# Output projection and MLP written out straight, with operand buffers of their own per block, GpSimd idle there, and VectorE in the order of TensorE's products

## The edit

`mlp` is written anew around the same products; the other stages are the same. The number of matmuls with weights stays at 1728 per block.

- No hardware loop: all five blocks and 16 groups are written out.
- Weights of `up` and of the projection come in columns of 128 (0.5 MB per load) with two raw buffers and three of high and low parts (`UB`). The low part moves from GpSimd to VectorE (`cols_lo`); GpSimd has no work.
- `mix_hi`, `mix_lo` and `h_hi`, `h_lo` are separate. The next block's `mix` is loaded in two halves and split during groups 3 to 6 (dilated heads) and 10 to 13 (differential heads); its head norm runs in groups 8 to 12 on one matmul with ones per head.
- The norm before the MLP: `up` takes `h * gain` unscaled, each chunk split as soon as the projection gives it. ScalarE squares the chunks, VectorE adds the squares up (`add_square`), one matmul with ones sums over the partitions (`sum_squares`, between the two up columns of group 0), and VectorE forms `per_token` = 1 / (mean square + eps), by which `split_u` multiplies the squared ReLU.
- ScalarE now squares the ReLU (`relus`) and rounds it (`u_cast`); VectorE keeps the multiplication by `per_token` and the low part (`u_rest`).
- The final norm is per tile of 104 tokens after the transposing back: ScalarE squares with an accumulated sum (`y_square`) and takes the root of one column, VectorE scales by root and gain row (`finish`). One tile each at the ends of groups 1 to 4 of the next block; the last block's four tiles at the end, in eight PSUM banks. Stores go through SyncE's queue.
- `x` is loaded in pieces of two chunks into two buffers. The bank of `down` is chosen by a running count.

```diff
-    GC = 256
-    NF = GC // P
+    NF = 2
+    OG, UG = KC, FF // (NF * P)
+    CG = OG + UG * NF
...
-    DB = 3
+    UB, DB = 3, 3
+    XB = 2
+    MIX_AT, HEAD_AT, X_AT = 3, 8, 12
...
-        up_raw = [sb(f"d_up_raw{i}", [P, KC, GC]) for i in range(2)]
-        up_hi = [sb(f"d_up_hi{i}", [P, KC, GC], F32R) for i in range(2)]
-        up_lo = [sb(f"d_up_lo{i}", [P, KC, GC], F32R) for i in range(2)]
+        up_raw = [sb(f"d_up_raw{i}", [P, KC, P]) for i in range(2)]
+        up_hi = [sb(f"d_up_hi{i}", [P, KC, P], F32R) for i in range(UB)]
+        up_lo = [sb(f"d_up_lo{i}", [P, KC, P], F32R) for i in range(UB)]
-        a_hi = sb("d_a_hi", [P, KC, W], F32R)
-        a_lo = sb("d_a_lo", [P, KC, W], F32R)
+        mix_hi, mix_lo = sb("d_mix_hi", [P, KC, W], F32R), sb("d_mix_lo", [P, KC, W], F32R)
+        h_hi, h_lo = sb("d_h_hi", [P, KC, W], F32R), sb("d_h_lo", [P, KC, W], F32R)
-        mix = sb("d_mix", [P, KC, W])
+        mix = sb("d_mix", [P, NP, W])
-        x_in = sb("d_x", [TT, TB, D])
+        x_in = [sb(f"d_x{i}", [TT, TB, XB * P]) for i in range(2)]
-        root = sb("d_root", [P, 2, W])
+        squares = sb("d_squares", [P, W])
+        per_token = sb("d_per_token", [P, W])
+        root = squares
+        own_sum = sb("d_own_sum", [TT, 2, 4])
+        gain_last = sb("d_gain_last", [P, D])
...
-        def groups(eng, step):
-
-            with eng.Fori(0, (UG - 4) // 2) as q:
-                for i in range(2):
-                    step(q * 2 + (2 + i), i)
...
+                def load_cols(n):
+                    if n >= NB * CG:
+                        return
+                    wait(sp, up_lo_ready, n - 1)
+                    b, s = n // CG, n % CG
+                    name, g = ("w_out", s) if s < OG else ("w_up", s - OG)
+                    src = io[name].rearrange("(c p) n -> p c n", p=P)[:, :, g * P:(g + 1) * P]
+                    sp.dma_start(up_raw[n % 2][:], src).then_inc(up_in[n % 2], 16)
...
-            @block.gpsimd
-            def _(pool):
-
-                with pool.Fori(0, NB * SG // 2) as q:
-                    for i in range(2):
-                        pool.wait_ge(up_hi_ready, q * 2 + (i + 1))
-                        pool.sem_inc(pool_gate, 1)
-                        nc.gpsimd.tensor_tensor(up_lo[i][:], up_raw[i][:], up_hi[i][:].bitcast(F32),
-                                                ALU.subtract).then_inc(up_lo_ready, 1)
...
+                def sum_squares(b):
+                    pe.wait_ge(sq_added, (b + 1) * (KC - 1))
+                    pe.wait_ge(head_rooted, (b + 1) * NH)
+                    nc.tensor.matmul(s_ps[:, 0:W], ones[:], squares[:], start=True, stop=True).then_inc(summed, 1)
...
+                    for g in range(UG + 1):
+                        if g < UG:
+                            up(b, g, 0)
+                            if g == 0:
+                                sum_squares(b)
+                            up(b, g, 1)
+
+                        def between(c):
+                            if b and g <= TB and c in (1, 3):
+                                t, half = g - 1, c // 2
+                                if half == 0:
+                                    pe.wait_ge(d_used, b * UG * KC)
+                                    pe.wait_ge(x_copied, (b + 1) * KC)
+                                    wait(pe, y_ready, 2 * y_no(b - 1, t))
+                                turn_y(b - 1, t, half, t_ps[half])
+                            if b < LAST and HEAD_AT < g <= HEAD_AT + NH and c == 4:
+                                sum_head(b + 1, g - HEAD_AT - 1)
+
+                        if g:
+                            down(b, g - 1, between)
...
+                def h_cast(b, c):
+                    n = b * KC + c
+                    act.wait_ge(h_ready, n + 1)
+                    nc.scalar.copy(h_hi[:, c, :], h[:, c % 2, :]).then_inc(h_hi_ready, 1)
+                    if c >= 2:
+                        act.wait_ge(sq_added, b * (KC - 1) + c - 1 - (c == 2) * 0)
+                    else:
+                        act.wait_ge(head_summed, (b + 1) * NH)
+                    nc.scalar.activation(square[:, c % 2, :], y[b % 2][:, c, :], ACT.Square).then_inc(squared, 1)
...
+                def relus(b, g, f):
+                    n = u_no(b, g, f)
+                    act.wait_ge(u_full, up_no(b, g, f) + 1)
+                    wait(act, u_ready, n - 1)
+                    nc.scalar.activation(relu[:, f, :], u_ps[f][:, 0:W], ACT.Relu).then_inc(relued, 1)
+                    act.wait_ge(relued, n + 1)
+                    nc.scalar.activation(relu[:, f, :], relu[:, f, :], ACT.Square).then_inc(u_squared, 1)
...
+                        cols_hi(out_no(b, c) + 2)
+                        copy_x(b, c)
...
+                            h_cast(b, c - 1)
+                    for g in range(UG):
+                        cols_hi(up_no(b, g, 0) + 2)
+                        if g == 0:
+                            h_cast(b, KC - 1)
+                        rows_hi(b, g)
+                        relus(b, g, 0)
+                        cols_hi(up_no(b, g, 1) + 2)
+                        if b < LAST and MIX_AT <= g < MIX_AT + NP:
+                            mix_cast(b + 1, g - MIX_AT)
+                        if b < LAST and HEAD_AT + 2 <= g < HEAD_AT + 2 + NH:
+                            mix_cast(b + 1, NP + g - HEAD_AT - 2)
+                        u_cast(b, g, 0)
+                        relus(b, g, 1)
+                        if b < LAST and HEAD_AT <= g < HEAD_AT + NH:
+                            head_square(b + 1, g - HEAD_AT)
+                        u_cast(b, g, 1)
+                        if b and 1 <= g < 1 + TB:
+                            y_square(b - 1, g - 1, t_ps)
+                            y_root(b - 1, g - 1)
+                        if b < LAST and HEAD_AT < g <= HEAD_AT + NH:
+                            head_root(b + 1, g - HEAD_AT - 1)
...
+                def token_scale(b):
+                    dve.wait_ge(summed, b + 1)
+                    link(nc.vector.tensor_scalar(per_token[:], s_ps[:, 0:W], 1.0 / D, EPS, ALU.mult, ALU.add))
+                    nc.vector.reciprocal(per_token[:], per_token[:]).then_inc(scale_ready, 1)
+                    dve.wait_ge(scale_ready, b + 1)
...
+                def split_u(b, g, f):
+                    n = u_no(b, g, f)
+                    part = u[:, f, :]
+                    dve.wait_ge(u_squared, n + 1)
+                    if g == 0:
+                        dve.wait_ge(h_split, (b + 1) * KC)
+                    else:
+                        dve.wait_ge(u_split, n - NF + 1)
+                    nc.vector.tensor_tensor(part, relu[:, f, :], per_token[:], ALU.mult).then_inc(u_ready, 1)
...
+                        cols_lo(out_no(b, c) + 2)
+                        add_out(b, c)
                         if c:
+                            h_rest(b, c - 1)
+                            add_square(b, c - 1)
+                    h_rest(b, KC - 1)
+                    add_square(b, KC - 1)
+                    for g in range(UG + 1):
+                        if g < UG:
+                            cols_lo(up_no(b, g, 0) + 2)
+                            if g == 0:
+                                token_scale(b)
+                            rows_lo(b, g)
+                            cols_lo(up_no(b, g, 1) + 2)
+                            split_u(b, g, 0)
+                            u_rest(b, g, 0)
+                            if b < LAST:
+                                if MIX_AT <= g < MIX_AT + NP:
+                                    mix_rest(b + 1, g - MIX_AT)
+                                if HEAD_AT + 2 <= g < HEAD_AT + 2 + NH:
+                                    mix_rest(b + 1, NP + g - HEAD_AT - 2)
+                            split_u(b, g, 1)
                         for c in range(KC):
+                            if g:
+                                add(b, g - 1, c)
+                            if c == 0 and g < UG:
+                                u_rest(b, g, 1)
+                        if b and 1 <= g <= TB:
+                            finish(b - 1, g - 1, t_ps)
+                        if b < LAST and HEAD_AT + 1 <= g < HEAD_AT + 1 + NH:
+                            head(b + 1, g - HEAD_AT - 1)
+                for t in range(TB):
+                    finish(LAST, t, (t_ps, u_ps, d_ps, t_ps)[t])```

Three places in the order of instructions. First VectorE in one written-out MLP group of a block (`d_dps` are the banks of down). Before:

```order
L1683 TENSOR_TENSOR d_down_lo<-d_down_raw,d_down_hi 128x2048
L1691 TENSOR_TENSOR d_u<-d_relu 128x416
L1695 CAST d_u_hi<-d_u 128x416
L1697 TENSOR_TENSOR d_u_lo<-d_u,d_u_hi 128x416
L1691 TENSOR_TENSOR d_u<-d_relu 128x416
L1695 CAST d_u_hi<-d_u 128x416
L1697 TENSOR_TENSOR d_u_lo<-d_u,d_u_hi 128x416
L1703 TENSOR_TENSOR d_y<-d_y,d_dps 128x416 x8
```

626 lines of the change are left out of this document (275 added, 351 removed).

## The computation

```python
h = x + mix @ w_out                                   # mix: dilated heads | differential heads, the latter per-head RMSNorm
y = h + square(relu(rmsnorm(h, norm_mlp) @ w_up)) @ w_down
y = rmsnorm(y, final_norm)                            # D = 1024, D_FF = 4096, 2080 tokens
```

## Where the time went without the edit

| | |
|---|---|
| time, median of 3 runs | 4384.48 us (4372.32 to 4386.01) |
| the profiled execution | 4382.42 us, span 4380.9 us, mean granted TensorE clock 0.953 |
| busy share of the span | PE 90%, PEld (weight load) 74%, DVE (VectorE) 51%, ACT (ScalarE) 34%, POOL (GpSimd) 32% |
| `mlp` within the span | 2462.8 to 4380.9 us |
| time that the DMA packets took | 33.3% of 16 engines' span on SyncE's queue, 13.8% on GpSimd's |

### Profiler output for the unedited kernel

How to read it: one execution, slowest core, us unless ns; L and a number is a source line. 1 busy time by engine, 2 the same in 40 slices (tenths; PEclk the granted TensorE clock), 3 DMA queues, 4 the chain that set the end, 5 groups by cost and what they waited for, 6 DMA issues and landing times. The chain is left out here.

```text
span 4380.9 us, 74883 instructions
## 1 busy us (share of the span) xinstructions
PE 3951.0 (90%) x25216; PEld 3222.4 (74%) x25216; DVE 2240.0 (51%) x4678; ACT 1499.9 (34%) x2489; POOL 1380.5 (32%) x884
## 2 busy tenths in 40 slices
PE   7996997999999978888888699989989989998998
PEld 6884785767677744444445489979988988997997
DVE  4433443555588833444444445655556564555554
ACT  2221223666666622222223332232233223223222
POOL 0002002888755532333333222222221222222221
PEclk9998998999999988989889899999999999999999
DMA  5876744111111088999899643233333333332331
GB/s 192 267 233 224 244 145 162 59 59 59 59 61 59 13 303 319 348 338 343 326 337 351 207 136 117 96 108 131 115 105 116 115 106 119 129 115 77 112 115 64
DMA packets 382951, 721.09 MB, mean 165 GB/s; under 512 B 28666, under 2 KB 219130, under 8 KB 377275
## 3 DMA queue, kind: packets, MB, share of 16 engines
q1 hardware_dynamic: 331871, 489.98, 33.3%
q0 software_dynamic: 47488, 218.01, 13.8%
q10 hardware_dynamic: 3291, 9.38, 0.8%
HBM read 649.63 MB, written 134.48 MB: 179 GB/s over the span
## 5 line engine op out<-in xcount | busy, mean ns | idle before, releaser
L1386 POOL TENSOR_TENSOR d_up_lo<-d_up_raw,d_up_hi 128x2048 fp32r<-128x2048 f32 x100 | 460.1, 4601 | 1419.1 <-ACT d_up_hi L1523 1419.1
L546 POOL TENSOR_SCALAR b_w<-b_w,b_inv 128x128 f32<-128x128 f32 (+7 forms) x192 | 578.8, 3025 | 426.6 <-DVE b_inv L698 256.0
L1391 PE MATMUL d_ups<-d_a_hi,d_up_hi 128*128 128x416 f32 x1600 | 567.6, 355 | 16.4 <-DVE d_a_lo L1678 15.8
L1393 PE MATMUL d_ups<-d_a_hi,d_up_lo 128*128 128x416 f32 x1600 | 565.6, 354 | 0.0
L1392 PE MATMUL d_ups<-d_a_lo,d_up_hi 128*128 128x416 f32 x1600 | 560.2, 350 | 0.0
L1391 PE MATMUL d_dps<-d_u_hi,d_down_hi 128*128 128x416 f32 x1280 | 461.1, 360 | 57.9 <-DVE d_y L1703 56.1
L1703 DVE TENSOR_TENSOR d_y<-d_y,d_dps 128x416 f32<-128x416 f32 x640 | 367.8, 584 | 225.5 <-PE d_dps L1393 223.6
L843 POOL DMA_DIRECT2D c_v<-in_v_cache x512 | 275.2, 538 | 599.2 <-issue 599.2
L1393 PE MATMUL d_dps<-d_u_hi,d_down_lo 128*128 128x416 f32 x1280 | 458.2, 358 | 0.0
L1392 PE MATMUL d_dps<-d_u_lo,d_down_hi 128*128 128x416 f32 x1280 | 454.0, 355 | 0.0
L898 PE MATMUL c_turn<-ident,c_k 128*128 128x128 f32 x2304 | 367.9, 300 | 68.5 <-ACT c_kT L1025 30.7
(11 more groups left out here) (161 smaller groups left out, 6359.6 us busy)
## 6 DMA issues: line engine op xcount, KB each, us to landing
c_k<-in_k_cache SPq DMA_DIRECT2D x512, 256.0 KB, 7.0
c_v<-in_v_cache POOLq DMA_DIRECT2D x512, 256.0 KB, 5.8
d_down_raw<-in_w_down SPq DMA_DIRECT2D x80, 1024.0 KB, 5.0
d_up_raw<-in_w_up SPq DMA_DIRECT2D x80, 1024.0 KB, 7.2
out_ka_win<-in_ka_state POOLq DMA_DIRECT2D x8, 4064.0 KB, 15.8
out_va_win<-in_va_state POOLq DMA_DIRECT2D x8, 4064.0 KB, 27.5
d_up_raw<-in_w_out SPq DMA_DIRECT2D x20, 1024.0 KB, 7.3
a_x<-in_x_prompt SPq DMA_DIRECT2D x32, 512.0 KB, 4.9
```

The lines of the kernel that those rows point to most:

```text
L546: nc.gpsimd.tensor_scalar(row, row, inv[:, u % RB, m:m + 1], None, ALU.mult).then_inc(w_ready, 1)
L1386: nc.gpsimd.tensor_tensor(up_lo[i][:], up_raw[i][:], up_hi[i][:].bitcast(F32), ALU.subtract).then_inc(up_lo_ready, 1)
L1391: nc.tensor.matmul(dst, w_hi, x_hi, start=first, stop=False)
L1393: return nc.tensor.matmul(dst, w_lo, x_hi, start=False, stop=last)
```

## On the chip

Faster: a run takes 4.0% less time than it did.

The changed kernel takes 4204.1 us (median of 4 runs, 4192.8 to 4212.4) against 4378.9 for the kernel before: a ratio of 0.960, 95% interval 0.9576 to 0.9624. The profiled execution took 4212.4, its span is 4210.9.

A forecast was written before the change was run, and what follows sets the result against it. TensorE's weight products set a floor of 326.6 us per block; transposes, sums and waits made 343.2 instead of 377.4. With start and end, `mlp` takes 1762.2 against 1918.1, the span 4225.0, the median 4229 us; range 4194 to 4290.

The forecast's parts named there:

- Start: Stage start to end of first projection chunk: heads' chain of 4.1 a head, 1.2 us earlier (4 earlier to 5 later).
- Norm: At the first down's fourth chunk, TensorE waits once per block behind VectorE's reciprocal: 3.9 us (0 to 8).
- Head groups: In four groups per block the heads' reciprocal and scaling delay the first add: 1.5 us a block (0 to 3).
- Clock: Time lost to the lower clock level: 1.7 us per block, half of block 4's 3.5 before.
- the reading of before: Some 51 us of old block 1 outside weight products; longest waits placed at VectorE's scaling of `y` beside GpSimd.
- Blocks: Block windows: 343.2 us for blocks 1 to 3, 340.2 for block 0, 334.0 for block 4.
- the end: From the last product to the kernel's end: 19.7 us instead of 28.9 (17 to 25).
- A: In the groups, the chain from column 0 to first add outruns its 0.67 us slack: 4328, half 4278; chance 0.17.
- B: In the projection, half-size weight loads bind, 1.2 us lost per pair, 24 us in all: 4253; chance 0.08.
- C: Nothing waits at the norm or the heads, 5.6 and 1.5 us less per block: 4195; chance 0.08.
- D: In every group TensorE waits because ScalarE and VectorE hand columns over slowly: 205 us, 4434; chance 0.04.
- E: Waits only move to other adds behind VectorE's longer order; blocks keep 19.2 us instead of 5.4: 4298; chance 0.05.

The follow-up runs named there:

- The run with the other start: Changed kernel with block 0's second `mix` half loaded at once into the unused `y` buffer, final gains' own semaphore, heads' squares first on ScalarE: 4200.0 us.
- the run with the longer chain: Changed kernel with VectorE forming the low part of each group's second weight column three times instead of once: 4354.6 us, ratio 0.9952.
- With `rows_lo` ahead: Changed kernel with the low part of group 0's down weights ahead of `per_token` in VectorE's order instead of behind it: 4193.8 us, ratio 0.9579.
- GpSimd nearly idle: Kernel before, with GpSimd forming the low part of only 16 of 256 columns per weight piece, the rest left zero: 4332.4 us, ratio 0.9903.

## Afterwards

### Why the prediction was right, and where it was not

Direction, mechanism and range held; the median came 25 below the forecast. The span was 14.1 below: 2.9 lie ahead of `mlp`, and in `mlp` the terms were off as follows. The other 11 lie between the profiled execution and the median: it was the slowest of its four runs, where that of before stood 2.1 below the median that the forecast went by. That the span came so near was in part luck: 4.9 too little at the start stood against 16.1 too much in the blocks and at the end.

- **Start: 38.7 predicted, 43.60 measured. This step failed.** It followed the heads' chain from link to link (4.2 a head, against 4.1), but not when it can begin. `load_mix` for the second half waits for `mix_ready` of the first, since both use one buffer; and VectorE's set-up, which all of this waits for, counts three small loads, one of which has become the 512 KB row of final gains. ScalarE's timeline shows both waits:

```profile
2475.05 1.86 ACT L1532 CAST d_mix_hi<-d_mix 128x416 fp32r<-128x416 f32 x4 [21.67 <-DVE d_gain_head L1645]
2476.81 1.99 ACT L1514 CAST d_up_hi<-d_up_raw 128x1024 fp32r<-128x1024 f32 x2
2482.53 0.99 ACT L1540 ACTIVATE d_square<-d_mix 128x416 f32<-128x416 f32 x2 [3.74 <-DMA d_mix<-mixT]
```

  The run with the other start won 9.8 of the start back. The first sum, 12.1 us into the stage before, came at 23.3. The step's outer bound of 5 later did hold it.
- **Norm: 3.9 per block predicted, 2.3 measured.** The mechanism was right, its size was not. Counted from column 0's start (2874.0), the chain went as worked out as far as `split_u` of group 0 (12.8, worked out 13.0). Behind it ScalarE had rounded group 1's weights at 18.3 instead of 19.0, so the first add ended at 25.0 instead of 26.2; and TensorE wanted it at 22.7 instead of 22.3, since four transposes ahead of the chunk had been left out.
- **Head groups: 1.5 per block predicted, nothing measured.** The wait for ScalarE, which the sum took as given, swallowed nearly all of the reciprocal: the first add of such a group ends 11.8 behind column 0's start, not 12.7.
- **Clock: 1.7 predicted, 1.6 measured in three of the five blocks.** Blocks 2 and 3, with and without the fall, lie 1.6 apart. Block 0 had none; with that and the terms of the norm and the heads it came out 4.2 lower than its 340.2. In the reading of before the lower level was taken to double a product's time; the rows behind the wait in block 1 show 0.35 against 0.189, so its 22 us cost nearer 10 than 11.
- **Blocks: 343.2 predicted, 340.6 twice and 339.0.** Products (0.189), sums (0.70) and transposes held. `cols_lo` at 1221 ns and `cols_hi` at 1041 fell on the line (1.22 and 1.06). Block 4 took 332.91 against 334.0, the end 18.26 against 19.7.
- **Rivals.** A: `cols_hi` and `cols_lo` stayed on the line, the slack in a plain group is 1.0 or a little more, not 0.67, and no group waits; that a longer chain is paid in every group was shown by the run with one. B: chunks stayed at 4.92, and half a load of `w_out` lands in 3.9, less than the 4.9 of the nearest row; two halves come to 7.8, a whole took 7.3 (medians from issue to landing), and both are hidden. The Trainium skill asks for pieces of 1 MiB or more for the rate ("DMA: Bandwidth & Descriptors", section "Bandwidth"); the trace agrees by no more than 7.8 against 7.3, and the time doesn't hang on it. C was half right (nothing at the heads, 2.3 at the norm). D and E fell: 2.3 us of waits per block are left of 19.2.
- **The reading of before was too narrow.** It named one place, VectorE's scaling beside GpSimd, for the longest waits. The same thing did happen at the block's end, where three quarters of the waits stood, and GpSimd came with 7.3 of the 13.8 us in all. But 6.5 were there without it: the heads' reciprocals between the adds, which the reading passed over. Put back into the change, they are the largest single part of the gain. The sum came out all the same, because it built the new block up from products, sums and the waits of the new order instead of taking single gains off the old one.

### What to carry to other kernels

Where TensorE's spacing is known, build the time of the new order up from it and follow each chain from its first load on, not from its first instruction; the chain's beginning was what was missed here. Put long one-off work (reciprocals, low parts) of the next block far ahead of its use and one piece per group, never between adds that free a bank. When one wait per block is left, look for what stands between the late result and the next use and can be done before: moving one pass of 2.3 us and its load took the whole wait and its lower clock.

### What the runs showed of the hardware

- A short wait can cost more than its length. In the change the clock fell behind waits of 2.2 us in three blocks (1.6 us each), but not behind the same wait in block 3 nor behind the 2.6 of block 0. With `rows_lo` ahead it stayed at 1.00 in every block, behind waits of 1.5 to 1.9. In block 1 of the run with the longer chain it fell behind the waits of 3.5 and 1.9 and behind one of the four of 1.75, and behind none of 1.2. The length of the wait alone doesn't settle it.
- A VectorE pass that is held by GpSimd shows as a longer pass, up to 2.79 us for one of 0.59 here and 4.92 for one of 0.58 before, with no wait in front.
- The low parts of the same weights on GpSimd cost 11.1 us per block in one order of VectorE's program (in passes of 4.6 us, against GpSimd nearly idle) and 4.1 in another (in passes of 2.5 us, against the same work on VectorE).
